# Splitting the modulation of a two-layer backbone: a third in the first stage, the rest as 40 pieces in the first scan

## The chip, the cores and the metric

One Trainium2 chip, of which the kernel uses one core. The metric is device time in microseconds (us) for one execution of the whole program. TensorE (PE) does matrix products, VectorE (DVE), ScalarE (ACT) and GpSimd (POOL) the elementwise work; SyncE (SP), ScalarE and GpSimd issue DMAs on queues of their own. PEld is TensorE's weight load.

## The reference

A backbone of two layers over 256 context rows and 1024 latent rows, all of width 1024, in f32. A conditioning vector for each of the two kinds of rows is turned by one matrix per layer into six vectors of 1024, and these scale, shift and gate the rows:

```python
act_c = jax.nn.silu(c)
act_cc = jax.nn.silu(c_ctx)
for i in range(DEPTH):
    mod_l = (act_c @ w_mod[i] + b_mod[i]).reshape(bsz, 6, 1, d)
    sh1, sc1, ga1, sh2, sc2, ga2 = [mod_l[:, j] for j in range(6)]
    mod_c = (act_cc @ w_mod[i] + b_mod[i]).reshape(6, d)
    p_l = ada_norm(x, g_mix[i], sh1, sc1) @ w_in[i]
    ...
    x = x + ga1 * (jnp.concatenate([ya_l, yb_l, yc_l], axis=-1) @ w_out[i])
    f_l = ada_norm(x, g_ffn[i], sh2, sc2).reshape(bsz * n_lat, d)
    ...
    x = x + ga2 * y[:bsz * n_lat].reshape(bsz, n_lat, d)
```

`ada_norm` is an RMS norm times (1 + scale), plus shift. Only sh1 and sc1, the first 2048 of the 6144 columns, are needed ahead of the input projection; ga1, sh2 and sc2 from the output projection on, ga2 after the experts. Between the projections stand two kinds of attention and a bidirectional state scan over chunks of 64 rows.

## The kernel before

The program runs stages one after the other, with a barrier of all engines between them: the modulation of layer 0, then for each layer the input projection, the attentions, the scan, the output projection and the experts, and at the end a combining stage. Each stage allocates its own tiles, and its work stands in one in-order program per engine, tied by semaphores.

**The first stage** (`modulation_phase`, L192 to L260) computes all 6144 columns of layer 0. SP loads w_mod as eight pieces of 128 x 6144 (L228, 3 MB each) into four buffers. For each piece TensorE multiplies the 128 x 2 conditioning values by twelve chunks of 512 columns (L258). Chunk c writes two rows of PSUM in the column strip 32 (c mod 4), so four chunks share a bank. At the end VectorE adds the bias chunk by chunk (L249) and SP and ScalarE store twelve chunks to DRAM (L217).

**The scan** (`scan_phase`, from L1359) treats the 20 chunks of 64 rows as ten pairs. It has eleven steps: step i prepares pair i ("ahead") and carries the state through pair i - 1 ("behind"). On TensorE a step has: running sums of the decay (`cum`, L1721), the read of the state (`read_x`, L1798 and L1802), `solve` (L1812), transposes (L1742), `update` (L1820), `read_out` (L1833 and L1837), Gram products for either chunk (`gram`, L1754), the decay of the whole chunk by one-column products (`end`, L1729), and then five levels that grow a triangular inverse. A level multiplies (`up`, L1767), VectorE masks the result (L1649, L1653), and TensorE adds to the inverse (`grow`, L1779, L1782, L1785). PSUM has eight banks; banks 4 to 7 are X (with the exponents of `end`), U, the state update and the output. POOL loads the constant tables in layer 0 (L1509 on) and clears a DRAM tensor for the experts in 68 stores of 256 KB (L1529), paced by the steps. SP loads the next pair and, after the first two, the output weights and the router's (L1487 on), for the stage that follows.

**The output projection** (`mix_output_phase`, from L1878) runs over ten tiles of 128 rows in layer 0 and eight in layer 1, pipelined by a fixed order. VectorE and ScalarE normalise the scan's output of tile t + 2 (L2062 on), TensorE transposes tile t + 1 (L2159), multiplies tile t by the output weights (`product`, L2169), transposes the normalised rows of tile t - 1 (L2180) and multiplies them by the router (L2187). In layer 0 the modulation of layer 1 stands in this row as three groups, at tiles 2, 5 and 8: POOL loads 8 MB of w_mod into one buffer (L1972), TensorE does 32 products (`modulate`, L2194), VectorE adds the bias (L2125) and POOL stores.

## Time and profile before

| | |
|---|---|
| median of 3 runs | 4811.72 us (4811.67 to 4816.69) |
| span of the profiled execution | 4811.6 us |
| PE busy, PEld busy | 4062.3 us (84%), 2401.7 us (50%) |
| DVE, ACT, POOL busy | 2163.3 us (45%), 1196.1 us (25%), 506.6 us (11%) |
| DMA | 927.52 MB, 193 GB/s in the mean |

The profile is one execution on the chip. Its span runs from the first to the last instruction, and the page gives no other time for the execution; the span is 0.1 us from the median. A timeline gives an instruction's start from the span's start, its length and, in square brackets, how long its engine had been idle and what ended that. A line that ends in "x32" merges 32 instructions. A product in f32 appears as two records, so 16 products are x32. Shares of busy time are means over stages with different limits; each stage is read by itself.

### The profile page before, as it was taken

To read this page: it belongs to the slowest core of one execution; us is meant where nothing else is said; L and a number is where in the kernel's file an instruction comes from. 1 tells how busy PE (TensorE), PEld (TensorE's weight loads), DVE (VectorE), ACT (ScalarE), POOL (GpSimd) and SP (SyncE) were. 2 spreads that over 40 slices of the span, in tenths; PEclk is the share of its full clock that TensorE was granted. 3 is DMA by queue.
4 is the path that set the end of the run, shared out by engine and by line. 5 is a ranking of instruction groups with operands and counts; after the bars stand their busy time and mean duration, and the time that the engine had idled before them with its cause. 6 is when DMAs were issued, how large, how long until landed. Compare 5 with 4: busy or idle time off the path is not lost. (4 is left out here: it accounts for less than half of the span.)

```text
span 4811.6 us, 90001 instructions
## 1 busy us (share of the span) xinstructions
PE 4062.3 (84%) x38594; PEld 2401.7 (50%) x38594; DVE 2163.3 (45%) x2888; ACT 1196.1 (25%) x1971; POOL 506.6 (11%) x522
## 2 busy tenths in 40 slices
PE   4998979978999795999959879799689979588893
PEld 1443545648888453444424444366588864333341
DVE  1465437755666543111116654477466656301014
ACT  0221126742322110001002211377223322000001
POOL 0232310001000100000003323100000000000001
PEclk7999969989999897999979999899899989799996
DMA  8467441014332765998976674400322223598996
GB/s 333 138 171 208 135 121 30 23 59 134 103 100 85 263 250 215 400 406 355 395 311 187 196 215 135 122 25 18 102 82 65 65 87 144 231 387 359 394 427 235
DMA packets 250854, 927.52 MB, mean 193 GB/s; under 512 B 36916, under 2 KB 100340, under 8 KB 221824
## 3 DMA queue, kind: packets, MB, share of 16 engines
q1 hardware_dynamic: 204312, 751.07, 42.1%
q0 software_dynamic: 28704, 117.20, 8.5%
q10 hardware_dynamic: 17480, 53.95, 2.8%
q8 instruction: 289, 4.73, 0.4%
q14 instruction: 69, 0.57, 0.0%
HBM read 717.07 MB, written 165.77 MB: 183 GB/s over the span
## 5 line engine op out<-in xcount | busy, mean ns | idle before, releaser
L855 PE MATMUL ps<-w,hT 128*128 128x480 f32 (+3 forms) x2240 | 889.1, 557 | 1.4 <-ACT hT L641 1.4
L2693 PE MATMUL ps<-w,xT 128*32 128x512 f32 (+2 forms) x3104 | 674.1, 618 | 69.1 <-DMA w<-in_e_w 64.1
L855 PEld LDWEIGHTS ps<-w,hT 128*128 128x128 f32 x2240 | 436.4, 199 | 433.2 <-issue 409.9
L2636 DVE TENSOR_TENSOR sg<-sg,ps 128x512 f32<-128x512 f32 x46 | 31.6, 688 | 981.0 <-ACT sg L2424 981.0
L2693 PEld LDWEIGHTS ps<-w,xT 128*32 128x32 f32 (+2 forms) x3104 | 240.0, 138 | 464.6 <-issue 451.5
L1167 DVE TENSOR_REDUCE nm<-ps 128x1 f32<-128x1280 f32 (+1 forms) x216 | 295.9, 1370 | 139.7 <-PE ps L1258 139.7
L2693 PE MATMUL ps<-w,hT 128*32 128x512 f32 (+2 forms) x1552 | 324.9, 594 | 3.5 <-ACT hT L2415 3.5
L1258 PE MATMUL ps<-KT,qs 32*128 32x512 f32 (+3 forms) x1200 | 283.7, 590 | 49.1 <-DMA ident<-in_k_ident 23.3
L1125 ACT ACTIVATE work<-ps,nm 128x1280 f32<-128x1280 f32 (+1 forms) x216 | 265.9, 1231 | 97.1 <-DVE nm L1167 92.9
L2169 PE MATMUL ps<-w_out,yT 128*128 128x512 f32 x576 | 256.0, 603 | 14.6 <-ACT yT L2009 14.6
L619 ACT ACTIVATE po<-ps 128x480 f32<-128x480 f32 (+3 forms) x140 | 75.2, 540 | 661.3 <-PE ps L855 656.7
L1767 PE MATMUL ps<-T,G 64*64 64x64 f32 x6400 | 209.6, 221 | 19.9 <-DVE TT L1638 17.2
L1271 PE MATMUL ps<-ident,work 128*128 128x128 f32 x1312 | 216.3, 292 | 6.5 <-ACT work L1132 4.1
L1271 PEld LDWEIGHTS ps<-ident,work 128*128 128x128 f32 x1312 | 141.4, 144 | 149.5 <-issue 71.9
L1132 ACT ACTIVATE work<-ps 128x512 f32<-128x512 f32 (+1 forms) x400 | 193.8, 517 | 88.2 <-PE ps L1271 86.7
L1767 PEld LDWEIGHTS ps<-T,G 64*64 64x64 f32 x6400 | 200.0, 137 | 22.5 <-issue 22.1
L2693 PEld LDWEIGHTS ps<-w,hT 128*32 128x32 f32 (+2 forms) x1552 | 114.4, 134 | 181.0 <-issue 174.4
L2169 PEld LDWEIGHTS ps<-w_out,yT 128*128 128x128 f32 x576 | 109.7, 193 | 150.1 <-issue 134.2
L1560 ACT ACTIVATE T<-ps 128x512 f32<-128x512 f32 x160 | 95.5, 597 | 308.4 <-PE ps L1782 203.4
L1659 DVE STREAM_TRANSPOSE TT<-T 128x512 f32<-128x512 f32 x160 | 113.8, 712 | 117.9 <-ACT T L1560 117.9
L1258 PEld LDWEIGHTS ps<-KT,qs 32*128 32x128 f32 (+1 forms) x1200 | 97.7, 194 | 133.7 <-issue 75.8
L1281 PE MATMUL ps<-work,V 128*64 128x128 f32 x2624 | 162.9, 279 | 1.6 <-ACT work L1132 1.5
(332 smaller groups left out, 5330.6 us busy)
## 6 DMA issues: line engine op xcount, KB each, us to landing
w<-in_e_w SPq DMA_DIRECT2D x192, 2048.0 KB, 20.2
wt<-in_w_mod SPq DMA_DIRECT2D x8, 3072.0 KB, 24.7
w_mod<-in_w_mod POOLq DMA_DIRECT2D x3, 8192.0 KB, 30.3
s_ye<-yo ACTq DMA_DIRECT2D x46, 512.0 KB, 10.7
w<-in_w_in SPq DMA_DIRECT2D x12, 1920.0 KB, 15.7
ra<-s_scan SPq DMA_DIRECT2D x160, 128.0 KB, 2.8
kb<-s_scan SPq DMA_DIRECT2D x160, 128.0 KB, 2.9
s_ye<-zero POOLq DMA_DIRECT2D x68, 256.0 KB, 3.4
```

The source lines that it names most:

```text
L855: mm = pe.matmul(ps[:, c, a - c0:b - c0], hT[i % 2][:, t, :], w[:, c, t, a - c0:b - c0], start=(t == 0), stop=(t == DT - 1))
L1125: act.activation(dst[:, 0:pt.keys], SCORE[n % 2][:, 0:pt.keys], ACT.Exp, bias=nm[:, m:m + 1], accum_out=sums[:, par, m:m + 1]).then_inc(ex ...
L1132: act.activation(dst[:, t * P:(t + n) * P], ps[:, bank, 0:n * P], ACT.Copy).then_inc(pT_done, 1)
L1167: dve.tensor_reduce(nm[:, m:m + 1], SCORE[n % 2][:, 0:pt.keys], AX.X, ALU.max, negate=True).then_inc(max_done, 1)
L1258: mm = pe.matmul(SCORE[n % 2][:, k0:k0 + w], qs[par][at, q, :], KT[at, kb, k0:k0 + w], start=True, stop=True)
L1271: tr = pe.transpose(ps[:, bank, t * P:(t + 1) * P], src[:, (t0 + t) * P:(t0 + t + 1) * P], ident[:])
L1281: mm = pe.matmul(ps[HD * kind:HD * kind + HD, bank, 0:P], V[:, t, v0:v0 + HD], src[:, t * P:(t + 1) * P], start=(t == 0), stop=(t == pt.kt ...
L1560: act.activation(T[:, j], bank(2 + j), ACT.Copy).then_inc(t_done, 1)
L1659: dve.transpose(TT[:, j], T[:, j]).then_inc(tt_done, 1)
L1767: mm = pe.matmul(bank(j)[half[z], h, :], G[par][half[z], j, z, h, C:P], T[half[z], j, h, :], start=True, stop=True)
L2169: mm = pe.matmul(ps[:, PB(t) + c, :], yT[:, q, :], w[:, q, c * 512:(c + 1) * 512], start=(q == 0), stop=(q == DT - 1))
L2693: mm = pe.matmul(ps[lo:hi, bank, :], xs[:, t, lo:hi], w[p % 3][:, t, cols], start=(t == 0), stop=(t == nt - 1), skip_group_check=len(tiles ...
```

## The change

The first stage keeps the first third of layer 0's columns: eight pieces of 128 x 2048, each with a buffer of its own, four products a piece, one bias add of 128 x 512 (over PSUM and a bias tile that were cleared first) and four stores.

The other two thirds of layer 0 and all three of layer 1 (`THIRDS`) are computed in the scan of layer 0, as 5 x 8 = 40 pieces of four products, four to a step, by `modulate(place)`. Place 0 stands behind the second `read_x`, places 1 and 2 between `up` and `grow` of levels 2 and 4, place 3 behind the last level. POOL loads each piece's 1 MB into one of two buffers when the piece two before it is done, and also loads the biases and stores the results. VectorE adds a bias at the start of every second step. The constant tables move behind POOL's fourth load, and the 68 clearing stores are spread between the loads. To free a PSUM bank, X and U share one, and the exponents of `end` go to the bank of the state update, so the second `update` of a step waits for their exponential. To free room in SBUF, the scan of layer 0 loads half of the output weights only.

The output projection loads the other half (2 MB) ahead of the second tile's inputs, and the first product waits for it. Its three groups, with their loads, adds and stores, are gone. The bank and wait changes of the scan hold for layer 1 too, where there are no pieces.

```diff
+MOD_N, MOD_C = 512, 4
+THIRD = MOD_N * MOD_C
+THIRDS = [(0, 1), (0, 2), (1, 0), (1, 1), (1, 2)]
...
-        wt = [sb(f"wt{b}", [P, 6 * D]) for b in range(WB)]
-        bias = sb("bias", [P, NBK, NW])
-        res = sb("res", [P, NBK, NW])
-        cond_in, sig_done, act_done, b_in = sem("cond_in"), sem("sig_done"), sem("act_done"), sem("b_in")
-        w_in = [sem(f"w_in{b}") for b in range(WB)]
-        w_used, added, stored = (sem(n) for n in ("w_used", "added", "stored"))
-        chunk = lambda t, c: t[32 * (c % QC):32 * (c % QC) + 2, c // QC, :]
-
-        def store(eng, first):
-            for c in range(first, NCH, 2):
-                eng.wait_ge(added, c + 1)
-                eng.dma_start(net.mod[0][:, c * NW:(c + 1) * NW], chunk(res, c)).then_inc(stored, 16)
+        wt = [sb(f"wt{n}", [P, THIRD]) for n in range(DT)]
...
                 for n in range(DT):
-                    if n >= WB:
-                        sp.wait_ge(w_used, n - WB + 1)
-                    src = ins["w_mod"][0].rearrange("(p t) n -> p t n", t=DT)[:, n, :]
-                    sp.dma_start(wt[n % WB][:], src).then_inc(w_in[n % WB], 16)
-                store(sp, 0)
+                    src = ins["w_mod"][0].rearrange("(p t) n -> p t n", t=DT)[:, n, 0:THIRD]
+                    sp.dma_start(wt[n][:], src).then_inc(w_in[n], 16)
+                sp.wait_ge(added, 1)
+                for c in range(0, MOD_C, 2):
+                    sp.dma_start(net.mod[0][:, c * MOD_N:(c + 1) * MOD_N], res[strip(c), :]).then_inc(stored, 16)
+                sp.wait_ge(stored, MOD_C * 16)
...
-                dve.wait_ge(b_in, NCH * 16)
-                dve.wait_ge(w_used, DT)
-                for c in range(NCH):
-                    q = slice(32 * (c % QC), 32 * (c % QC) + 2)
-                    dve.tensor_tensor(chunk(res, c), ps[q, c // QC, :], chunk(bias, c), ALU.add).then_inc(added, 1)
+                dve.wait_ge(b_in, MOD_C * 16)
+                dve.wait_ge(summed, 1)
+                dve.tensor_tensor(res[:], ps[:, 0, :], bias[:], ALU.add).then_inc(added, 1)
...
+                    pe.wait_ge(w_in[n], 16)
+                    for c in range(MOD_C):
+                        mm = pe.matmul(ps[strip(c), 0, :], act[:, n, :], wt[n][:, c * MOD_N:(c + 1) * MOD_N],
                                        start=(n == 0), stop=(n == DT - 1))
-                    mm.then_inc(w_used, 1)
+                mm.then_inc(summed, 1)
...
+    MODULATES = layer < DEPTH - 1
+    OWN = DT // 2 if MODULATES else DT
+    FILLERS = len(THIRDS) * DT if MODULATES else 0
+    PER_STEP = FILLERS // PAIRS
+    net.w_out = net.ahead.enter_context(nc.sbuf_tensor(nc_name("w_out"), [P, OWN, D], F32))
...
-        bX, bU, bS, bO = 4, 5, 6, 7
+        bX = bU = 4
+        bM = 5
+        bS = bE = 6
+        bO = 7
...
+                def load_mod(n):
+                    l, third = THIRDS[n // DT]
+                    if n >= 2:
+                        pool.wait_ge(w_mod_used, n - 1)
+                    src = ins["w_mod"][l].rearrange("(p t) n -> p t n", t=DT)[:, n % DT, third * THIRD:(third + 1) * THIRD]
+                    pool.dma_start(w_mod[n % 2][:], src).then_inc(w_mod_in[n % 2], 16)
...
+                if MODULATES:
+                    load_mod(0)
+                    load_mod(1)
+                    pool.memset(bias[:], 0.0).then_inc(bias_clear, 1)
+                    pool.wait_ge(bias_clear, 1)
+                    load_bias(0)
                 if layer == 0:
-                    pool.wait_ge(top_done, PAIR)
+                    load_mod(2)
+                    load_mod(3)
...
+                    pieces = [(b, c) for b in range(min(BLOCKS), NB) for c in range(D // CW)]
+                    cleared = 0
+                    for n in range(4, FILLERS):
+                        load_mod(n)
+                        while cleared * (FILLERS - 4) < len(pieces) * (n - 3):
+                            b, c = pieces[cleared]
                             pool.dma_start(net.ye[b * P:(b + 1) * P, c * CW:(c + 1) * CW], zero[:]
                                            ).then_inc(ye_clear, 16)
-                            pieces += 1
-                    pool.wait_ge(ye_clear, 16 * pieces)
+                            cleared += 1
+                        if n % DT == 1:
+                            g = n // DT - 1
+                            store_mod(g)
+                            load_bias(g + 1)
+                    store_mod(len(THIRDS) - 1)
...
+                    def add_bias(g):
+                        dve.wait_ge(bias_in, 16 * MOD_C * (g + 1))
+                        if g > 0:
+                            dve.wait_ge(mod_stored, 16 * MOD_C * g)
+                        dve.wait_ge(w_mod_used, DT * (g + 1))
+                        dve.tensor_tensor(res[:], ps[:, bM, :], bias[:], ALU.add).then_inc(mod_added, 1)
+
+                    if i > 0 and PER_STEP and i * PER_STEP % DT == 0:
+                        add_bias(i * PER_STEP // DT - 1)
...
+                        if j == 1 and ahead:
+                            pe.wait_ge(end_exp, k)
...
+                    def modulate(place):
+                        if not (ahead and place < PER_STEP):
+                            return
+                        n = i * PER_STEP + place
+                        q = n % DT
+                        pe.wait_ge(w_mod_in[n % 2], 16 * (n // 2 + 1))
+                        if q == 0 and n > 0:
+                            pe.wait_ge(mod_added, n // DT)
+                        for c in range(MOD_C):
+                            mm = pe.matmul(ps[strip(c), bM, :], net.act[:, q, :], w_mod[n % 2][:, c * MOD_N:(c + 1) * MOD_N],
+                                           start=(q == 0), stop=(q == DT - 1))
+                        mm.then_inc(w_mod_used, 1)
...
                     if behind:
                         read_x(1)
+                    modulate(0)
                     if ahead:
...
                         for j in range(PAIR):
                             up(l, j)
+                        if l in (2, 4):
+                            modulate(l // 2)
                         for j in range(PAIR):
                             grow(l, j)
+                    modulate(3)
...
                 sp.dma_start(ident[:], ins["k_ident"]).then_inc(ident_in, 16)
+                if OWN < DT:
+                    src = ins["w_out"][layer].rearrange("(t p) n -> p t n", p=P)
+                    sp.dma_start(w_rest[:], src[:, OWN:, :]).then_inc(rest_in, 16)
                 load_y(1)
...
-                def load_group(g):
-                    cols = slice(g * QC * NW, (g + 1) * QC * NW)
-                    src = ins["w_mod"][layer + 1].rearrange("(p t) n -> p t n", t=DT)[:, :, cols]
-                    pool.dma_start(w_mod[:], src).then_inc(w_mod_in, 16)
...
-                for g in range(1, len(GROUP_AT)):
-                    pool.wait_ge(mod_ps, g)
-                    load_group(g)
...
-                    if t - 1 in GROUP_AT:
-                        add_bias(GROUP_AT.index(t - 1))
...
+                    if t == 0 and OWN < DT:
+                        pe.wait_ge(rest_in, 16)
...
-                def modulate(g):
-                    pe.wait_ge(w_mod_in, 16 * (g + 1))
-                    for q in range(DT):
-                        for c in range(QC):
-                            mm = pe.matmul(ps[strip(c), FB + 1, :], net.act[:, q, :], w_mod[:, q, c * NW:(c + 1) * NW],
-                                           start=(q == 0), stop=(q == DT - 1))
-                    mm.then_inc(mod_ps, 1)
...
-                    if t in GROUP_AT:
-                        modulate(GROUP_AT.index(t))
```

On TensorE, in the scan of layer 0, this stood from the first Gram product of a step to the product of the second level (names: `kbc` and `rac` are the transposed decayed keys and queries, `X`, `T`, `Ym`, `TT` the parts of the inverse, `G` the Gram matrices):

```order
L1754 MATMUL ps<-rac_1,kbc 128x128 x16
L1812 MATMUL ps<-X,inv_1 64x64 x16
L1729 MATMUL ps<-ones,lw 64x1 x32
L1754 MATMUL ps<-rac_1,kbc 128x128 x16
L1820 MATMUL ps<-vu_1,kbt_1 64x64 x16
L1833 MATMUL ps<-state,rac_1 64x64 x16
L1837 MATMUL ps<-vu_1,G_1 64x64 x16
L1767 MATMUL ps<-T,G_1 64x64 x32
L1779 MATMUL ps<-Ym_1,TT_1 64x64 x32
L1767 MATMUL ps<-T,G_1 64x64 x32
```

And this stands there now, with a piece (`w_mod_1`, `act`) at places 0 and 1:

```order
L1916 MATMUL ps<-w_mod_1,act 2x512 x4
L1817 MATMUL ps<-rac_1,kbc 128x128 x16
L1875 MATMUL ps<-X,inv_1 64x64 x16
L1792 MATMUL ps<-ones,lw 64x1 x32
L1817 MATMUL ps<-rac_1,kbc 128x128 x16
L1885 MATMUL ps<-vu_1,kbt_1 64x64 x16
L1898 MATMUL ps<-state,rac_1 64x64 x16
L1902 MATMUL ps<-vu_1,G_1 64x64 x16
L1830 MATMUL ps<-T,G_1 64x64 x32
L1842 MATMUL ps<-Ym_1,TT_1 64x64 x32
L1830 MATMUL ps<-T,G_1 64x64 x32
L1916 MATMUL ps<-w_mod_1,act 2x512 x4
```

Every step has four such rows of L1916; the order of the others is the same.

On SP's queue, at the start of the output projection of layer 0, this stood behind the first tile's state outputs (`y_1<-s_yd`), from its gate and bias on:

```order
L1935 DMA gb_1<-s_gb 128x1024
L1938 DMA y_1<-s_y 128x512
L1949 DMA ident<-in_k_ident 128x128
L1931 DMA y_1<-s_yd 128x512
L1932 DMA y_1<-s_yd 128x512
L1935 DMA gb_1<-s_gb 128x1024
```

And now:

```order
L2014 DMA gb_1<-s_gb 128x1024
L2017 DMA y_1<-s_y 128x512
L2028 DMA ident<-in_k_ident 128x128
L2031 DMA w_rest<-in_w_out 128x4x1024
L2010 DMA y_1<-s_yd 128x512
L2011 DMA y_1<-s_yd 128x512
L2014 DMA gb_1<-s_gb 128x1024
```

The second half of the output weights stands ahead of all loads of the second tile.

On POOL's queue, in the scan of layer 0, the last table, the cleared tile and the clearing stores (`s_ye<-zero`) now alternate with the pieces' loads:

```order
L1566 DMA t_room_row<-in_k_room 32x32
L1569 MEMSET zero 128x512
L1526 DMA w_mod_1<-in_w_mod 128x2048
L1577 DMA s_ye<-zero 128x512 x2
L1526 DMA w_mod_1<-in_w_mod 128x2048
L1577 DMA s_ye<-zero 128x512 x2
```

The 68 stores stood in one row behind the cleared tile before.

## Rows read from the trace of the kernel before

**Rows 1.** The page's head: the span.
```profile
span 4811.6 us, 90001 instructions
```

**Rows 2.** Timeline of the first stage: start, length, engine, line, [idle <- what ended it].
```profile
11.85 4.09 PE L258 MATMUL ps<-wt,act 128*2 128x512 f32 x24 [11.85 <-DMA wt<-in_w_mod]
...
63.91 2.76 PE L258 MATMUL ps<-wt,act 128*2 128x512 f32 x24 [1.99 <-DMA wt<-in_w_mod]
...
66.81 8.58 DVE L249 TENSOR_TENSOR res<-ps,bias 2x512 f32<-2x512 f32 x12 [63.30 <-PE ps L258]
...
77.51 0.37 SPq L381 DMA_DIRECT2D x<-in_ctx  x1
```

**Rows 3.** Window at the start of layer 0's output projection; clock, DMA share, GB/s last.
```profile
1600.00:1608.00 8.00, 1.94 (x8) 1.57 (x8) 4.51 (x8) 1.46 (x2) 5.93 (x12) 0.50 1.04 408
```

**Rows 4.** TensorE's timeline in layer 0's output projection, and the modulation products by their tile.
```profile
1613.31 16.73 PE L2169 MATMUL ps<-w_out,yT 128*128 128x512 f32 x32 [5.56 <-ACT yT L2009]
...
1651.50 13.98 PE L2169 MATMUL ps<-w_out,yT 128*128 128x512 f32 x32
...
1669.37 7.05 PE L2194 MATMUL ps<-w_mod,act 128*2 128x512 f32 x64
1676.35 14.00 PE L2169 MATMUL ps<-w_out,yT 128*128 128x512 f32 x32
...
L2194 PE MATMUL ps<-w_mod,act x192: 591/592/593, 1669.4 to 1796.7; 128*2 128x512 f32 x192
```

**Rows 5.** TensorE's timeline in layer 1's output projection: first and third product.
```profile
3974.51 15.45 PE L2169 MATMUL ps<-w_out,yT 128*128 128x512 f32 x32 [6.86 <-ACT yT L2009]
...
4009.74 13.98 PE L2169 MATMUL ps<-w_out,yT 128*128 128x512 f32 x32
```

**Rows 6.** Timeline, start of layer 0's output projection: first load; second tile's first work.
```profile
1592.43 0.35 SPq L1931 DMA_DIRECT2D y<-s_yd  x1
...
1608.01 0.69 DVE L2062 TENSOR_TENSOR y<-y 128x512 f32<-128x512 f32 x1 [2.46 <-DMA y<-s_yd]
```

**Rows 7.** TensorE's timeline in one scan step of layer 0, and part of the last.
```profile
1277.26 2.06 PE L1754 MATMUL ps<-rac,kbc 64*128 64x128 f32 x32
...
1283.19 2.77 PE L1754 MATMUL ps<-rac,kbc 64*128 64x128 f32 x32 [1.16 <-DVE TT L1638]
1285.89 1.97 PE L1820 MATMUL ps<-vu,kbt 128*64 128x64 f32 x32
...
1288.88 1.15 PE L1837 MATMUL ps<-vu,G 128*64 128x64 f32 x32
1289.96 2.08 PE L1767 MATMUL ps<-T,G 64*64 64x64 f32 x64
1291.94 2.08 PE L1779 MATMUL ps<-Ym,TT 64*64 64x64 f32 x64
...
1296.04 2.08 PE L1782 MATMUL ps<-Ym,TT 64*64 64x64 f32 x64 [0.15 <-DVE Ym L1653]
...
1312.67 1.99 PE L1721 MATMUL ps<-lw,tri 64*128 64x512 f32 x8 [0.89 <-DVE inv L1664]
...
1541.43 2.06 PE L1754 MATMUL ps<-rac,kbc 64*128 64x128 f32 x32 [1.15 <-DVE TT L1638]
1543.41 1.15 PE L1820 MATMUL ps<-vu,kbt 128*64 128x64 f32 x32
```

**Rows 8.** TensorE's timeline in step 0 of that scan: the first Gram.
```profile
1064.20 2.06 PE L1754 MATMUL ps<-rac,kbc 64*128 64x128 f32 x32 [1.41 <-DVE kbc L1629]
```

**Rows 9.** VectorE's timeline at the start of the step after: the first scaling.
```profile
1314.97 1.22 DVE L1623 TENSOR_TENSOR rat<-ra,rat 128x1024 f32<-128x1024 f32 x1 [2.44 <-ACT rat L1545]
```

**Rows 10.** The three 8 MB loads of layer 0's output projection, from issue to landing.
```profile
DMA to landing us min/median/max: 30.3/30.3/45.9
```

**Rows 11.** Windows of the scan: first and last of nine; granted clock third from last.
```profile
1100.00:1150.00 50.00, 45.78 (x1149) 41.32 (x1147) 31.25 (x39) 14.90 (x22) 13.32 (x25) 0.97 0.43 115
...
1500.00:1550.00 50.00, 45.37 (x1189) 41.00 (x1186) 31.76 (x40) 15.64 (x23) 3.19 (x6) 1.00 0.28 82
```

107 lines of the change are left out of this document (50 added, 57 removed).

## Prediction

> **What bounds the kernel now.** I read the page first, then, stage by stage, the timeline of the three places that the change touches, the chain of waits at each, and the windows for DMA. The span is 4811.6 us [rows 1], against a median of 4811.72 us of the three timed runs (4811.67 to 4816.69). So nothing worth counting lies around the span, and I take the sum from 4811.7.
>
> The first stage is a DMA wait and a tail. TensorE gets its first row of weights at 11.85 us and its eighth at 63.91 us, each time "<-DMA wt<-in_w_mod" [rows 2]: the reader is to see seven gaps of (63.91 - 11.85) / 7 = 7.44 us for 3 MB each. After it stand twelve adds on VectorE (8.58 us for twelve, so 0.72 each, ending at 75.39) and their stores. The next stage issues its first load at 77.51. No engine of that stage can start before.
>
> The output projection of layer 0 is bound by TensorE. From its third tile on, one piece of matmul follows the other with no idle worth naming, and the modulation groups stand in that row: group 0 starts at 1669.37, the next tile's product at 1676.35, so 6.98 us each [rows 4]. Three groups there are (192 records, 64 a group). In the trace an f32 product is two records, since a group is 8 x 4 products; so one of the new pieces (4 products) is 8 records and 6.98 / 8 = 0.87 us when pieces stand in a row. One record lasts 592 ns [rows 4], and eight take 872: the four column strips do run beside each other.
>
> In the scan a step takes 51.6 us (the second Gram starts at 1283.19 and, five steps later, at 1541.43). TensorE works through it with short waits for VectorE: 0.15 us ahead of the growth of the inverse, 1.16 ahead of the second Gram, 0.89 ahead of the next step's sums [rows 7]. It is in a chain with VectorE and ScalarE, so what is put in front of a waited-for matmul costs its whole length.
>
> **The first stage.** The bytes fall to a third, so a landing takes 7.44 / 3 = 2.48 us. The flow began at 11.85 - 7.44 = 4.41, and all eight loads can be issued at once, so the last is in at 4.41 + 8 x 2.48 = 24.25. Then come one piece (between 1.03 us at full clock and about twice that at half: 1.5), one add instead of twelve (0.72, with its wait 0.85), the stretch from the last add to the next stage's first load (77.51 - 75.39 = 2.12 [rows 2]) and 0.3 for a second store per queue: 29.0 us. Gain 48.5. Rows of 8 KB may stream worse than rows of 24 KB: an 8 MB load with 8 KB rows took 30.3 us at best [rows 10], beside other traffic; with that rate the last row is in at about 32, and the gain is 41. Should the tail shrink too, it is 50. I take 47.5, near the first stage's own rate, since that row is for the same weights with nothing beside it. The memsets and the bias loads (4 instead of 12) lie under the weight loads.
>
> **The output projection.** What goes: 3 x 6.98 = 20.9 us of TensorE time in an unbroken row. Their DVE adds and their loads go too. The first 8 MB load no longer crowds the opening: from the first to the third product it took 1651.50 - 1613.31 = 38.19 us, against 4009.74 - 3974.51 = 35.23 in layer 1, which has no groups [rows 4, 5]. Gain 3.0.
> What comes: 2 MB of the output weights on SP's queue, ahead of the second tile's y loads, with a wait of the first product for them. That wait is not what ends last; the second tile's y is. ScalarE's copy for the first product is queued behind work on that tile, which starts at 1608.01, "<-DMA y<-s_yd", 15.6 us after the stage's first load [rows 6], and product 0 follows 5.3 us later. The DMA is full there: 408 GB/s from 1600 to 1608 [rows 3]. 2.1 MB at that rate is 5.1 us. Bounds: 0, if the 2 MB only take the room that the absent 8 MB load leaves; 10.2, if the POOL queue's broadcasts get as many bytes in between. I take 5.5, near the plain rate.
> Together -20.9 - 3.0 + 5.5 = -18.4 us, between -24 and -13.
>
> **The scan of layer 0.** Forty pieces, four to a step. Each is four products of another tile shape (128 rows x 32 columns). A change of shape costs something: 32 records of 128*64 hold the next shape up for 1289.96 - 1288.88 = 1.08 us, while 64 records followed by their own shape take 1291.94 - 1289.96 = 1.98, 0.031 each [rows 7]. So a switch is about 1.08 - 32 x 0.031 = 0.09 us.
> The Trainium skill says in "TensorEngine Tiling (Array Packing)", Key Properties: "Changing tiling mode (not just tile) drains the TensorE". The row agrees with it and prices it at 0.09. Were a switch free, the sum below would be 22.2 instead of 27.7, and the time 4768.
> Place 0, ahead of the first Gram [rows 7]: no wait there, and a switch stood there already; 0.87 + 0.09 = 0.96.
> Places 1 and 2, between the product of level 2 (4) and its growth: two new switches, 0.15 us of waiting used up: 0.87 + 0.18 - 0.15 = 0.90 each. The copies on ScalarE and transposes on VectorE behind the growth move by the same amount, so later waits don't give it back.
> Place 3, after the last growth: there TensorE waits 0.89 us for VectorE's sum anyway. 0.87 + 0.18 less that, taken as 0.1; if this cover were gone it is 1.05 a step.
> A step: 0.96 + 2 x 0.90 + 0.1 = 2.86; nine of them 25.7. In step 0 place 0 lies in a wait of 1.41 us [rows 8], so that step costs 1.9. Sum 27.7 us. Bounds: 22 with free switches; 39 if a lone piece costs its whole latency (0.44 + 0.59 + 0.18 = 1.2) at three places and 0.3 at the fourth.
> The five bias adds on VectorE stand ahead of a wait of 2.44 us for ScalarE's exponentials [rows 9]; behind them is the scaling that waits for those anyway. Nothing, and if that cover is gone 0.7 x 5 = 3.5.
> The wait for the exponential ahead of the second update: ScalarE takes it during the second Gram, which alone is 2.1 to 2.8 us. Nothing. One bank for X and U: the copies that free it were waited for before. Nothing; this holds for layer 1's scan too.
> POOL: the first two loads (2 MB) share the DMA with the scan's opening loads, 0.5 us (0 to 2). The constant tables now come behind the fourth load, nothing waits for them before the experts. Zeroing and stores are spread between loads. A load is issued when the piece two before it is done. The shortest lead is from place 1 to place 3: 1312.67 - 0.89 - 1296.04 = 15.7 us [rows 7], plus the pieces. 1 MB must land within that; 8 MB took 30.3 [rows 10]; an eighth of that is 3.8, with the time of a completion on top.
>
> **Sum.** 4811.7 - 47.5 - 18.4 + 27.7 + 0.5 = 4774.0 us.
>
> **The clock.** In the step shown the second Gram takes 2.77 us and the update behind it 1.97, against 2.06 and 1.15 in the last step [rows 7], which ran at the upper level of 2.4 GHz throughout; the longer ones lie partly at 1.2 GHz, behind a stretch of one-column matmuls and a wait. Of nine windows of 50 us the granted clock reads 0.97 in the first and 1.00 in the last alone [rows 11], so such a stretch, 1.5 us dear, comes about once a step, eight times in all. The pieces stand elsewhere in the step, so I leave it. If they spared all of them it is 12 us less; if each step met one more, some 15 more.
>
> **Rivals.**
> 1. The pieces keep the clock up in the scan: 4774 - 12 = 4762. For it: place 0 puts dense work ahead of the quiet stretch. Against it: the quiet stretch itself is unchanged.
> 2. The DMA gives less back: weights of the first stage at the slower rate (+6.5), y of the second tile 10.2 late (+4.7), some latency of the pieces (+3): 4788. For it: DMA is full at the opening of the output projection [rows 3], and the 8 MB loads were slow [rows 10].
> 3. Slower than before: the loads of the pieces land late, on POOL's single queue behind two zeroing stores of 256 KB each, beside the scan's own loads. TensorE then stands at place 3 with the whole next step queued behind it. Break-even: the gain left is 37.7 us, so 3.8 a step, reached when a load takes 15.7 + 0.9 + 3.8 = 20.4 us. At 30.3 us, what an 8 MB load takes, some 14 a step are lost: about 4910. Against it: these loads are an eighth as large, and the scan's DMA is far from full.
> 4. The change moves work but not the end: the input projection would wait for its own weights as long as before, so that the first stage's gain is given back, and the other two cancel: 4811.7 - 18.4 + 28.2, about 4821. Against it: its first loads are issued only after the first stage's end.
>
> **How the numbers follow.** Forecast 0.66, own range 4764 to 4784; rival 1 0.10; rival 2 0.17; rival 3 0.05; rival 4 0.02. Predicted 4774. Leaving out rivals 3 and 4 and a little at either end, the range is 4758 to 4792. A measurement of this kernel tells 0.2%, about 10 us, from no change. Faster: the forecast and rivals 1 and 2, less a little for a sum of bad ends: 0.91. Within: 0.03, slower: 0.06.
>
> **What would show it.** In the profile of the changed kernel: the input projection's first load at 28 to 31 us; TensorE's eight-record pieces some 0.9 apart from their followers, with a scan step of about 54.5 instead of 51.6 us, and no wait of TensorE for the weights of a piece; the sum of the scan's opening unchanged; in the output projection no group, the period of layer 1 from tile to tile throughout, 35.23 / 2 = 17.6 us [rows 5], and product 0 some 26 us after the stage's first load. I am wrong if a piece waits for its DMA, if a step grows by more than 4 us or less than 2, if the first stage ends after 36 us, or if the first product of the output projection comes before 21 us or after 31.

## The result, and the profile after

The changed kernel takes 4792.1 us (median of 18 runs, 4784.7 to 4808.3), the kernel before beside it 4811.7 (18 runs): ratio 0.9965, 95% interval 0.9956 to 0.9973. It is faster by 19.6 us, about half of the 37.7 forecast, and 0.1 us above the range of 4758 to 4792. The sign was right, the size wrong. The profile after:

```profile
span 4792.9 us, 90059 instructions
```

The span is cut where a stage issues its first load, as in [rows 2, 6]; the output projection ends at GpSimd's first memset of the experts' stage (1830.39 before, 1809.92 after).

| stage | before, us | after, us | difference | forecast |
|---|---|---|---|---|
| first stage | 77.5 | 28.4 | -49.1 | -47.5 |
| input projection and attention, layer 0 | 958.0 | 955.7 | -2.3 | 0 |
| scan, layer 0 | 556.9 | 602.5 | +45.6 | +28.2 |
| output projection, layer 0 | 238.0 | 223.2 | -14.7 | -18.4 |
| all that follows | 2981.2 | 2983.0 | +1.8 | 0 |

The two misses are the scan, by 17.4 us, and the output projection, by 3.7. The first stage went as told. Its end, in order of time (start, length, engine, line, operation, tiles, and in brackets the idle time before with what ended it):

```profile
23.86 1.04 PE L261 MATMUL ps<-wt,act 128*2 128x512 f32 x8 [1.43 <-DMA wt<-in_w_mod]
25.04 0.69 DVE L252 TENSOR_TENSOR res<-ps,bias 128x512 f32<-128x512 f32 x1 [21.80 <-PE ps L261]
28.44 0.37 SPq L384 DMA_DIRECT2D x<-in_ctx  x1
```

The last weights are in at 23.9 us (24.25 forecast), one add stands where [rows 2] had twelve, and the next stage's first load goes out at 28.44.

The output projection of the changed kernel, VectorE's second tile and TensorE's first products, the stage's first load being at 1586.68:

```profile
1611.33 0.69 DVE L2116 TENSOR_TENSOR y<-y 128x512 f32<-128x512 f32 x1 [12.55 <-DMA y<-s_yd]
1616.64 5.64 PE L2217 MATMUL ps<-w_out,yT 128*128 128x512 f32 x8 [15.65 <-ACT yT L2063]
1622.12 3.60 PE L2217 MATMUL ps<-w_rest,yT 128*128 128x512 f32 x8
```

The second tile's y is there 24.7 us after the stage began, against 15.6 in [rows 6], and product 0 starts at 30.0 against 20.9: 9.1 us later, where 5.5 were forecast. These 3.6 us are the whole miss of this stage, so the groups' removal gave what it should.

In the scan a step (from one first sum to the next) takes 57.1 us on average from the second to the tenth, 51.8 before. The mean hides steps from 53.9 to 62.6 us. Two windows of the changed kernel, each one step (length, busy us and records of PE, PEld, DVE, ACT, POOL, then granted clock, DMA share, GB/s):

```profile
1107.78:1161.68 53.90, 50.09 (x1237) 42.17 (x1233) 32.70 (x41) 15.64 (x23) 9.91 (x19) 1.00 0.59 184
1161.68:1224.29 62.61, 55.05 (x1236) 46.07 (x1232) 31.98 (x40) 15.64 (x23) 6.39 (x12) 0.89 0.54 162
```

The first is shorter than the forecast 54.5; the second, with the same work for TensorE, is 8.7 us longer, and its granted clock is 0.89. Here is the end of the second on TensorE:

```profile
1208.65 1.04 PE L1916 MATMUL ps<-w_mod,act 128*2 128x512 f32 x8
1209.62 0.32 PE L1845 MATMUL ps<-Ym,TT 64*64 64x64 f32 x3
1211.39 1.97 PE L1845 MATMUL ps<-Ym,TT 64*64 64x64 f32 x61 [1.44 <-issue]
1213.19 2.03 PE L1830 MATMUL ps<-T,G 64*64 64x64 f32 x64
1215.38 0.33 PE L1848 MATMUL ps<-TT,Ym 64*64 64x64 f32 x2 [0.15 <-DVE Ym L1707]
1218.97 3.57 PE L1848 MATMUL ps<-TT,Ym 64*64 64x64 f32 x62 [3.27 <-issue]
1222.48 1.89 PE L1916 MATMUL ps<-w_mod,act 128*2 128x512 f32 x8
1224.29 2.14 PE L1784 MATMUL ps<-lw,tri 64*128 64x512 f32 x8
```

TensorE stops in the middle of a row of equal products, after 3 of 64 and after 2 of 64, and the reason is "issue": it waits for nothing that a semaphore shows. After the longer stop the 62 products take 3.57 us where 64 take 2.08, and a piece 1.89 where it takes 1.04: the granted clock has fallen. Just before, GpSimd had issued a load of a piece and two clearing stores:

```profile
1210.02 0.54 POOL L1526 DMA_DIRECT2D w_mod<-in_w_mod  x1 [8.72 <-PE ps L1916]
1210.55 1.07 POOL L1577 DMA_DIRECT2D s_ye<-zero  x2
```

The DMA view says what was late. Of its queues, q8 carries instructions (289 packets, 4.73 MB in the execution, 16 KB a packet), q0 what GpSimd issues, q1 what SP issues. The seven microseconds from 1209 to 1216, then the one from 1216 to 1217 (packets, MB, share of the 16 engines):

```profile
q0 software_dynamic: 249, 1.42, 66.7%
q1 hardware_dynamic: 68, 0.10, 5.5%
...
q0 software_dynamic: 64, 0.18, 45.8%
q8 instruction: 1, 0.02, 6.1%
```

From 1209 to 1216 no packet of instructions came; the next came as the load and the stores ran out, and TensorE went on behind it. The same kind of stretch in the kernel before, from 1299 to 1300, 1300 to 1304 and 1304 to 1305:

```profile
q1 hardware_dynamic: 118, 0.20, 89.7%
q8 instruction: 1, 0.02, 6.2%
...
q1 hardware_dynamic: 366, 0.59, 57.6%
...
q1 hardware_dynamic: 64, 0.10, 29.7%
q8 instruction: 1, 0.02, 5.9%
```

A packet came every 4 to 5 us there, and TensorE did not stop. The Trainium skill says in "Runtime: NRT & Kernel Launch", Instruction fetch mechanics, that each engine refills its instructions in blocks of 16 KiB over a DMA queue of its own, and that the cost of crossing a block is "mostly hidden". The trace agrees on the block; hidden it was in steps 1 to 10 before, and not always in steps with a piece's load under way.

In the scan of the changed kernel the waits of TensorE put down to "issue" are 15, 18.6 us together; before they are 2, 3.0 us, both in step 0, where the 4 MB load of the output weights ran (issued at 1084.4, landed 13.8 us later; the stops end at 1093.0 and 1099.0):

```profile
PE ps L1782 <- issue: 3.0, 2, 1.6
```

Such waits are called stops from here on. Two things in the traces tie them to the packets of q8. Counted over all of TensorE's records (products, weight loads and those of its sequencer), any two stops of a kernel lie a multiple of 256 records apart, to within one, as if each packet brought 256. And each of the 15 ends 1.0 to 1.5 us after such a packet has ended. The 164 stops in the first scans of all the kernels in the table below keep to both, with 1.0 to 1.8 us.

### The profile page after: what moved, and what is told of

Read it like the earlier page. It is cut to its first block and busy times, and to the rows that moved or that the text cites. A ratio compares the mean times of both kernels' runs of the same rounds, so it can differ in the third digit from the quotient of the medians.

```text
span 4792.9 us, 90059 instructions
## 1 busy us (share of the span) xinstructions
PE 4060.6 (85%) x38594; PEld 2398.5 (50%) x38594; DVE 2157.7 (45%) x2881; ACT 1195.4 (25%) x1971; POOL 532.3 (11%) x575
## 3 DMA queue, kind: packets, MB, share of 16 engines
q0 software_dynamic: 31856, 134.05, 10.2%
q8 instruction: 289, 4.73, 0.4%
## 5 line engine op out<-in xcount | busy, mean ns | idle before, releaser
L2217 PE MATMUL ps<-w_out,yT 128*128 128x512 f32 x416 | 188.0, 605 | 22.8 <-ACT yT L2063 22.8
L1845 PE MATMUL ps<-Ym,TT 64*64 64x64 f32 x3840 | 126.0, 220 | 34.7 <-DVE Ym L1707 29.9
```

The source lines that it names most:

```text
L1845: mm = pe.matmul(o, TT[half[z], j, h, :], Ym[half[z], j, h, :], start=False, stop=True, skip_group_check=True)
L2217: mm = pe.matmul(ps[:, PB(t) + c, :], yT[:, q, :], w_rows(q)[:, c * 512:(c + 1) * 512], start=(q == 0), stop=(q == DT - 1))
```

## The experiments

Theory A: packets of TensorE's instructions are held up on the DMA engines behind the loads of the pieces, and behind those and the clearing stores together. Rivals: the pieces themselves cost all of it (B), the granted clock (C), stores alone (D), the size of the rows (P). Where pieces are left out the later layers get other modulation rows, so only the first scan is compared. It is read from each kernel's own profile; a step is the mean from the second first sum to the tenth. One execution stands for each scan. The kernels "stores after the landing" and "the same, half of w_out later" have the same code in the scan and differ by 1.4 us and by 7 against 13 stops; all that follows the first output projection takes from 2975 to 2990 us in the kernels that compute every piece. So differences of a few us are not read.

| kernel | first scan, us | step, us | stops: number, us | whole kernel, us (ratio to before, 95%) |
|---|---|---|---|---|
| before | 556.9 | 51.8 | 2, 3.0 | 4811.7 |
| after | 602.5 | 57.1 | 15, 18.6 | 4792.1 (0.9956 to 0.9973) |
| no loads | 576.1 | 53.8 | 0 | not compared |
| loads, narrow products | 593.3 | 55.6 | 18, 29.5 | not compared |
| other places | 617.6 | 58.4 | 32, 45.8 | 4807.5 (0.9980 to 1.0002) |
| stores last | 614.3 | 54.9 | 14, 15.6 | 4805.3 (0.9978 to 1.0006) |
| rows of 2 KB | 593.4 | 55.9 | 10, 9.8 | 4784.0 (0.9904 to 0.9946) |
| stores after the landing | 588.1 | 55.2 | 7, 7.4 | 4771.0 (0.9893 to 0.9923) |
| the same, half of w_out later | 589.5 | 55.5 | 13, 12.3 | 4769.8 (0.9890 to 0.9922) |
| the same, other places | 590.8 | 55.8 | 24, 28.2 | 4786.6 (0.9930 to 0.9962) |
| quarters in a chain | 714.8 | 69.1 | 9, 9.0 | 4894.2 (1.0149 to 1.0194) |
| quarters, other places | 723.1 | 69.6 | 5, 3.9 | 4905.6 (1.0158 to 1.0215) |
| 2 KB, stores after landing | 584.5 | 54.4 | 5, 4.8 | 4771.1 (0.9891 to 0.9918) |
| halves in a chain | 593.8 | 55.3 | 10, 8.0 | 4785.6 (0.9915 to 0.9944) |

**No loads.**
```diff
                     if n >= 2:
-                        pool.wait_ge(w_mod_used, n - 1)
+                        return
...
-                        pe.wait_ge(w_mod_in[n % 2], 16 * (n // 2 + 1))
+                        pe.wait_ge(w_mod_in[n % 2], 16)
```


> Only the first two of the 40 pieces of w_mod in the scan are loaded; the other 38 pieces multiply what lies in the two buffers, so 38 MB less are moved and the modulation rows of the layers beyond the first third are not those of the weights. The 40 runs of products, the bias loads, the stores and the clearing stores stay. The first scan took 602.5 us in the changed kernel and 556.9 before. Theory A (TensorE's stops inside its runs of 64 x 64 products, 16.4 us in 13 stops, come from instructions that are late behind the 1 MB loads on the DMA engines): the stops go, the scan takes 580 to 588 us, about 27 more than before. Rival B (the pieces themselves, their switches of shape and their order cost all of the 45.6 us): the stops or their time stay, 598 to 604 us. Rival C (the granted clock, not the supply): scan between 585 and 602 with the clock of the stretches the same as now.

Scan 576.1 us and not one stop. So of the 45.6 us the pieces cost 19.2. The other 26.4 are the loads with the clearing stores beside them, for this run moves the stores too: with no load to wait for, GpSimd issues them in five bursts of 11 to 15, and such a burst stops nothing. Rivals B and C fall (C wanted 585 us or more). The pieces were cheaper than theory A had them (27). Two steps of this kernel by windows, then one of the kernel before:

```profile
1216.39:1270.72 54.33, 51.14 (x1236) 43.34 (x1232) 32.64 (x41) 15.65 (x23) 12.05 (x23) 0.97 0.45 144
1163.37:1216.39 53.02, 49.57 (x1236) 41.86 (x1232) 31.96 (x40) 15.65 (x23) 0.00 (x0) 1.00 0.27 72
```
```profile
1261.28:1312.67 51.39, 47.37 (x1200) 42.88 (x1201) 31.96 (x40) 15.65 (x23) 3.19 (x6) 0.97 0.35 105
```

At the same granted clock of 0.97 these two are 54.33 - 51.39 = 2.94 us apart, near the forecast's 2.86, but it is a dear pair: the six such steps of this kernel take 54.12 us on average and the seven before 51.75, 2.4 apart. Two of the eight steps here run at 1.00 throughout and take 53.0. Before, the mean of the steps is 51.84, here 53.84: 2.0 a step. That the pieces keep the clock up is not shown: the second scan has no pieces and the same code in the changed kernel and in the run "stores after the landing", and none of its eight steps runs at 1.00 in the one, four (50.5 us each) in the other. A piece stands 0.97 us ahead of what follows it at three places (two of them here, with the row behind each):

```profile
1179.35 1.04 PE L1916 MATMUL ps<-w_mod,act 128*2 128x512 f32 x8
1180.32 2.06 PE L1817 MATMUL ps<-rac,kbc 64*128 64x128 f32 x32
...
1198.03 1.04 PE L1916 MATMUL ps<-w_mod,act 128*2 128x512 f32 x8
1199.00 2.08 PE L1845 MATMUL ps<-Ym,TT 64*64 64x64 f32 x64
```

Where the 26.4 us went: the stretch from the second first sum to the tenth, in the changed kernel and in this one.

```profile
1053.21:1509.93 456.72, 415.90 (x9860) 349.02 (x9857) 259.26 (x324) 125.22 (x184) 65.73 (x125) 0.96 0.58 179
```
```profile
1055.57:1486.29 430.72, 405.71 (x9861) 343.46 (x9857) 258.46 (x324) 125.17 (x184) 46.09 (x88) 0.98 0.35 106
```

The first is 26.0 us longer. The 13 stops in it are 16.4 us, and TensorE is busy 10.2 us longer with the same number of records, at a granted clock of 0.96 against 0.98. By an estimate 0.02 of 431 us, some 9 us, of those are the clock's. Stops and longer products together are 26.6, so they cover it.

**Loads, narrow products.**
```diff
-  mm = pe.matmul(ps[strip(c), bM, :], net.act[:, q, :], w_mod[n % 2][:, c * MOD_N:(c + 1) * MOD_N],
+  mm = pe.matmul(ps[strip(c), bM, 0:1], net.act[:, q, :], w_mod[n % 2][:, c * MOD_N:c * MOD_N + 1],
...
```


> All 40 loads stay with their waits, but each of the four products of a piece is one column wide where it was 512, so TensorE spends some 0.2 us on a piece; the modulation rows beyond the first third are left uncomputed but for one column of each strip. Theory A (loads hold up the supply of instructions): the stops inside the 64 x 64 products stay, 10 us or more, and the scan takes 570 to 580 us, against 556.9 before and 602.5 with whole pieces. Rival B (the pieces' own time and switches): no stops, scan 557 to 566 us.

The waits of TensorE by line in this kernel's scan (total us, times, longest):

```profile
PE ps L1848 <- issue: 13.0, 5, 3.0
PE ps L1845 <- issue: 10.7, 6, 3.3
PE ps L1830 <- issue: 5.1, 6, 1.6
```

With almost no work of the pieces left the scan still takes 36.4 us more than before, 29.5 of it in 18 stops, more than the theory expected (13 to 23 us longer). The stops come with the loads, and the products of the pieces are not needed for them. That they rise when the pieces shrink is what one would see if a piece gives the instructions time to arrive; that was not measured by itself.

**Stores last.** All clearing stores stand behind the fortieth load.
```diff
-                        while cleared * (FILLERS - 4) < len(pieces) * (n - 3):
-                            ...
+                    for b, c in pieces:
+                        pool.dma_start(net.ye[b * P:(b + 1) * P, c * CW:(c + 1) * CW], zero[:]).then_inc(ye_clear, 16)
...
```


> The clearing stores of the routed rows stand behind all 40 loads on GpSimd's queue, where two or three stood behind each load. Theory A1 (the loads alone hold up the instructions): stops stay in the steps that only load, about as many (10 to 17 us), scan 598 to 604 us. Theory A2 (loads and stores together do): the steps in which only loads run have no stops of over 0.5 us, the stops gather in the last step, where all stores are issued, and the scan takes 585 to 595 us. Rival B (pieces): 602 us with the same stops.

For the steps the second form of theory A nearly holds: from 1090 to 1490 us, where loads run alone, there are six stops of 0.2 to 0.6 us (it allowed 0.5), and a step is 54.9 us, 1.1 more than without loads and 2.2 less than in the changed kernel. So most of the cost comes where loads and stores are under way together. For the scan none of the forecasts held: 614.3. The stores, 68 of them at once, fall on the last step and its output, 25 us longer than in the changed kernel (102.3 us from the last first sum to the stage's end, 76.8 there), with stops of up to 3.9 us. The window at its end:

```profile
1507.00:1597.00 90.00, 58.76 (x1498) 52.02 (x1496) 31.55 (x42) 15.17 (x25) 39.32 (x74) 0.90 0.67 236
```

GpSimd is issuing for 39 us of it and the DMA engines are at 0.67. Here stores without loads of pieces were enough for stops, with 68 issued in a row; the bursts of 11 to 15 in the run without loads were not.

**Other places.** The first piece behind the decay ends, the third a level earlier, where TensorE waits.
```diff
-                    modulate(0)
                     if ahead:
                         gram(0)
...
                     if ahead:
                         end()
+                    modulate(0)
+                    if ahead:
                         gram(1)
...
-                        if l in (2, 4):
-                            modulate(l // 2)
+                        if l in (2, 3):
+                            modulate(l - 1)
```


> The pieces of a step stand where TensorE waits in the trace: the first behind the decay ends and ahead of the second half's gram (it waits 1.16 us there in the kernel before), the second behind the third level's first products (l=2, as now), the third behind the fourth level's (l=3, a wait of 1.5 us there), the fourth as now. Loads and stores are unchanged. Theory A and the price list of places: 0.9 us less for the first piece and some 0.6 for the third in each of ten steps, so the scan is 12 to 18 us shorter than 602.5 with the stops unchanged, and the kernel 12 to 18 us under the changed kernel's 4792.1. Rival B (a switch of shape costs wherever it stands): scan within 4 us of 602.5.

A miss for both: 15 us longer instead of 12 to 18 shorter, with 32 stops:

```profile
PE ps L1845 <- issue: 22.5, 13, 3.1
PE ps L1830 <- issue: 18.3, 12, 2.5
```

What the places save is eaten by 27 us more of stops. Two pieces now stand close together, so two loads with their stores do too, and the run of products from the fourth level to the end has no piece left in it. Which of the two makes the stops was not told apart.

**Rows of 2 KB.**
```diff
-  pool.dma_start(w_mod[n % 2][:], src).then_inc(w_mod_in[n % 2], 16)
+  for c in range(MOD_C):
+      cols = slice(c * MOD_N, (c + 1) * MOD_N)
+      pool.dma_start(w_mod[n % 2][:, cols], src[:, cols]).then_inc(w_mod_in[n % 2], 16)
...
```


> Each 1 MB load of w_mod is four loads of 256 KB with rows of 2 KB where it had rows of 8 KB; places, clearing stores and products are as in the changed kernel. Rival P (what holds up TensorE's instructions is the size of the packets ahead of them): stops fall from 15 to under 6, scan 585 to 595 us. Theory A2 (it is how much loads and stores ask of the DMA engines at once): the same bytes at the same time, so stops stay at 12 to 30 us and the scan at 598 to 612 us.

Between the two: the scan is that of P (593.4), the stops are not (10; P wanted under 6, A 12 or more). Smaller rows, with the same bytes at the same time, take about half of the stops' time away. In the trace the load's packets of 8 KB (0.37 us each, the median) are gone, and packets of 4 KB (0.16 us) stand in their place. The Trainium skill says in "DMA: Bandwidth & Descriptors", Queues, rings and completion order, that a DMA engine takes turns among its queues packet by packet; by that an instruction packet waits less behind short ones, and the run agrees in direction, 9.8 against 18.6 us.

**Stores after the landing.** One line ahead of the clearing stores of a load:
```diff
+                        pool.wait_ge(w_mod_in[n % 2], 16 * (n // 2 + 1))
                         while cleared * (FILLERS - 4) < len(pieces) * (n - 3):
```


> One wait more on GpSimd's queue: the two clearing stores behind a load of w_mod are issued once that load has landed (some 5 us), so a load and a clearing store are never under way together. Nothing else differs from the changed kernel. Theory A2 (loads and stores together hold up the instructions): stops in the steps after the first fall under 4 us, a step takes 54 to 55.3 us (it took 54.9 where only loads ran, 53.7 without loads, 57.1 now), the scan 583 to 590 us against 602.5, and the kernel 12 to 20 us under the changed kernel's 4792.1, so 4772 to 4780. Rival D (stores hold them up by themselves as soon as the pieces fill TensorE's waits): stops stay at 10 us or more, scan 597 to 605. Rival E (the wait delays the next load so that a piece waits for w_mod): waits for w_mod in the trace, scan over 600.

588.1 us in the scan, steps of 55.2, and the kernel 4771.0: 21 us under the changed kernel, from one wait on an idle queue. Stops went from 18.6 to 7.4 us, of which 3.7 stand behind step 0 (theory A2: under 4). D falls, and so does E, as no piece waits for its weights. The scan accounts for 14 of the 21 us; the rest is within what single executions differ by. The longest stop that is left stands where one stood. The same row of products in the changed kernel, then in this one:

```profile
1279.36 1.64 PE L1848 MATMUL ps<-TT,Ym 64*64 64x64 f32 x25 [2.46 <-issue]
```
```profile
1279.53 0.97 PE L1849 MATMUL ps<-TT,Ym 64*64 64x64 f32 x25 [2.48 <-issue]
```

Both stop with 25 of the 64 products left: a fixed point of the program, where by the count of records one packet of instructions ends and the next begins. Whether it is a stop depends on when the next packet comes.

**The same, and half of the output weights later.** Behind the second tile's y on SP's queue, with TensorE's wait at the fifth product.
```diff
+                load_y(1)
                 if OWN < DT:
                     ...
                     sp.dma_start(w_rest[:], src[:, OWN:, :]).then_inc(rest_in, 16)
-                load_y(1)
...
+                            if t == 0 and c == 0 and q == OWN:
+                                pe.wait_ge(rest_in, 16)
```


> As the run before it in the list, and the second 2 MB half of the output projection's weights is loaded behind the second tile's y where it was ahead of it; TensorE waits for it at the fifth of the eight products of the first tile, where it waited ahead of all. Theory (the late second tile is what the output projection's opening lost): the second tile's y lands 5 to 10 us earlier, the projection's first product starts 26 us or less after the stage's first load (30.0 now, 20.9 before), and the stage takes 215 to 220 us against 223.2; kernel 4 to 8 us below the run with the wait alone. Rival (the half then lands too late and product 0 waits as long): stage within 2 us of 223.

The opening in this kernel (the stage's first load at 1575.77):

```profile
1591.49 0.69 DVE L2117 TENSOR_TENSOR y<-y 128x512 f32<-128x512 f32 x1 [3.46 <-DMA y<-s_yd]
1596.79 6.58 PE L2218 MATMUL ps<-w_out,yT 128*128 128x512 f32 x8 [6.55 <-ACT yT L2064]
1603.56 3.70 PE L2218 MATMUL ps<-w_rest,yT 128*128 128x512 f32 x8 [0.19 <-DMA w_rest<-in_w_out]
```

The second tile is there at 15.7 us and product 0 starts at 21.0, as before the change; for the half TensorE waits 0.19 us. The stage takes 215.7 us against 223.2. So the order on SP's queue was the whole of the opening's loss. The kernel as a whole, 4769.8, cannot be told from 4771.0 (4 to 8 less were expected): the runs of both spread over 9 and more us, and its scan had 13 stops to the other's 7, with the same code there.

**The same, other places.** The edits of the last run and of the other places together.

> Both edits of the run before it, and the first piece of a step behind the decay ends, the third behind the fourth level's first products, as in the run of the other places, which was 15 us longer in the scan with 45 us of stops. If those stops came from loads and stores together, they go here, and the places then save what TensorE waited there: 0.9 and some 0.6 us in each step, scan 570 to 580 us. If the places bring the stops by themselves (denser runs of 64 x 64 products, loads closer together or beside the step's own loads), the scan is 590 us or more.

590.8 us: the second case, by a little. 24 stops and 28.2 us of them, and yet a scan as long as with the pieces at their first places, so by these two profiles the places save some 15 us and the stops take them. The profiles flatter the places: this one is of the fastest of four executions, 19 us under their median, the other of the slowest of five. The kernel's 4786.6 is worse than 4769.8. That the denser order needs its instructions sooner than they come is the likely reading, not a measured one.

**Quarters in a chain, with either places.**
```diff
+  for c in range(MOD_C):
+      cols = slice(c * MOD_N, (c + 1) * MOD_N)
+      if c > 0:
+          pool.wait_ge(w_mod_in[n % 2], 16 * (MOD_C * (n // 2) + c))
+      pool.dma_start(w_mod[n % 2][:, cols], src[:, cols]).then_inc(w_mod_in[n % 2], 16)
...
```


> Each 1 MB load of w_mod is four loads of 256 KB, and each is issued once the one before it has landed, the two clearing stores behind the last; so at most 256 KB of a load and two stores lie ahead of a packet of TensorE's instructions. The second half of the output projection's weights is loaded behind the second tile's y. Theory A (packets of instructions wait on the DMA engines behind the bytes issued at once): stops under 4 us in all after the first step, scan 576 to 583 us (576.1 with no loads, 588.1 with whole loads and the stores after them), kernel 4756 to 4765. Rival F (the loads cost by their bytes alone, whatever is issued at once): scan 586 to 592, kernel 4767 to 4773.

> The same, with the first piece of a step behind the decay ends and the third behind the fourth level's first products. Theory A and the prices of the places: 0.9 and some 0.6 us less in each step and no stops, scan 565 to 575 us, kernel 8 to 14 us under the run with quarters alone. Rival G (denser runs of 64 x 64 products stop for instructions even so): stops of 10 us or more, and a scan within 5 us of the run with quarters alone, or over it.

Both far off: 714.8 and 723.1 us. The chain itself was sized wrongly. TensorE's waits for a piece in the kernel with the first places, and GpSimd's issues of one load's last two quarters, its stores and the next load:

```profile
PE ps L1921 <- DMA w_mod<-in_w_mod: 89.7, 19, 9.0
```
```profile
1247.88 0.54 POOL L1530 DMA_DIRECT2D w_mod<-in_w_mod  x1 [4.21 <-DMA w_mod<-in_w_mod]
1251.10 0.54 POOL L1530 DMA_DIRECT2D w_mod<-in_w_mod  x1 [2.68 <-DMA w_mod<-in_w_mod]
1254.38 1.08 POOL L1582 DMA_DIRECT2D s_ye<-zero  x2 [2.75 <-DMA w_mod<-in_w_mod]
1255.45 0.54 POOL L1530 DMA_DIRECT2D w_mod<-in_w_mod  x1
```

These quarters take 3.2 to 4.8 us from issue to issue (the first of this load took 8.2), a load with its stores about 17 on average, and a step is four loads, 69 us: GpSimd's chain bounds it. This is the third rival of the prediction made real, by the rate of a chain and not by one late load. That fewer stops came (9.0 and 3.9 us) proves little, as TensorE was slower anyway.

**Rows of 2 KB, stores after the landing, half later.** The edits of three runs above.

> Each load of w_mod is four loads of 256 KB with rows of 2 KB, issued at once, the two clearing stores behind their landing, and the second half of the output projection's weights behind the second tile's y: the edits of the run with rows of 2 KB (10 stops, scan 593.4) and of the run with the stores after the landing and the later half (13 stops, scan 589.5) together. Theory P+A2 (packets of instructions wait behind both: the rows of 8 KB and the stores): stops under 5 us, scan 578 to 586, kernel 4756 to 4766. Rival (one of the two was noise of the run, each gives what the other gives): scan 587 to 593, kernel 4766 to 4776.

584.5 us, 5 stops, 4.8 us, so the scan lies in the range of theory P+A2, though only 3.6 and 5.0 us under the runs with whole loads; it is 8.4 us from the scan with no loads. The kernel's 4771.1 does not: it wanted 4756 to 4766. The ratio to its own runs of before, 0.9904, is that of the two runs with whole loads (0.9908 and 0.9906), so the scan's 4 us do not show in the time.

**Halves in a chain.** Two loads of 512 KB each, the second behind the first.

> Each load is two of 512 KB with rows of 4 KB, the second issued once the first has landed, the stores behind the second, the later half of the output projection's weights as before it in the list. In the run with quarters a chain of four took 17 us for a load where a piece comes every 13.6, so pieces waited 90 us in all for w_mod. Theory: a chain of two takes 9 to 11 us, no piece waits, stops under 8 us, scan 580 to 588 us, kernel 4760 to 4768. Rival: two landings still keep some pieces waiting (over 5 us in all), scan 590 or more.

Neither: no piece waited, yet the scan took 593.8. Its step is 55.3; the first sums of step 1 come 74.3 us after the scan's start, against 69.1 in the changed kernel, and the step after them takes 59.9. So some 5 us of it lie in the opening. That GpSimd has four loads and the tables to issue one behind the other there is a likely reason, not a measured one; the rest was not followed.

## Why the prediction was right and wrong

- **First stage: right.** -49.1 against -47.5, inside its bounds of 41 to 50; the rate of the old weights held with rows of 8 KB.
- **Output projection: the term that was mis-sized is the second half of the weights, 5.5 for 9.1 us.** The mechanism was the one named, the second tile's y behind 2 MB on SP's queue. The bytes were charged at the DMA's full rate; the later y was nearer the upper bound of 10.2, which counted as many bytes of GpSimd's queue in between, and from 1587 to 1612 that queue did move 4.19 MB beside SP's 4.84. Put behind the y, the same half cost nothing.
- **Scan, price of the pieces: about right place by place, too dear in sum.** A piece with its switches took 0.97 us, where 0.96 (place 0) and 1.05 (places 1 and 2, before the 0.15 of waiting is taken off) were put down. A step grew by 2.4 us at the same granted clock and by 2.0 over all, where 2.86 were forecast. Step 0 cost nothing, where 1.9 were forecast: step 1 starts 69.1 us into the scan, 69.3 before. In all the pieces cost 19.2 us instead of 27.7. Some of their steps ran at a granted clock of 1.00, as the first rival said, but as the second scan has such steps without pieces, its mechanism is not shown.
- **Scan, the loads of the pieces: the step that failed.** The prediction asked one thing of a load, whether its piece would wait for it, and rightly answered no (1 MB landed in 6.0 us, the median, within a lead of 15.7). It charged 0.5 us for everything else; the loads, with the clearing stores beside them, cost 26.4. It did not ask who else is on the DMA engines: the packets of TensorE's own instructions. The row that told it was in the trace of before: the only stops there stood in step 0, beside the 4 MB load. A sign of being wrong that it named came true, a step longer by more than 4 us (5.3). With the stores apart and short rows 18 of the 26.4 us came back.
- **The split of the 26.4 us:** stops first, 16.4 us behind step 0, and then some 10 us of products that took longer, at a granted clock of 0.96 against 0.98. That the stops bring the lower clock is read from the step at 0.89, where 8.7 us were lost and 4.7 of them in stops; no run shows it by itself.
- **No wait for the tables, for X and U in one bank or for the bias adds** showed in TensorE's waits: as said.
- **Rivals 3 and 4:** no piece waited and nothing was given back. Rival 2 gave nearly the time that was measured, 4788, with the right reason for the output projection and a wrong one for the rest, so that was luck.

Left open: whether the same loads from a hardware queue would hold up instructions as much (not tried; the 4 MB load beside the two stops of before was on SP's queue), how much of the cost is due to loads alone in the changed kernel, and why shrinking or moving the pieces makes more stops.

## What to carry to other kernels

A load that is hidden for its consumer still has a price: on the DMA engines it stands ahead of the packets that bring the instructions, and a run of small products, where a packet lasts some 4 us (4.3 between the two stops shown first), feels it first. Before filling idle DMA time, look in the trace for "issue" waits inside runs of equal instructions, and at the gaps between packets of the instruction queue. Keep loads and stores from being under way together: one wait on an idle queue was worth 21 us, as much as the whole change had given, and order on a queue (first what the next engine waits for, then the rest) cost nothing to mend.

## What was not expected

- A packet of 16 KB of instructions can be over 3 us late on DMA engines whose mean share in that step is 0.54, and behind that stop of 3.27 us the granted clock was down for the next products (64 x 64 products: 62 in 3.57 us against 64 in 2.08).
- Moving pieces into TensorE's own waits made the scan longer by 15 us.
- With the same code and no pieces, none or four of the eight steps of the second scan run at a granted clock of 1.00, the others at 0.97 or 0.93 to 0.94; a step at 1.00 takes 50.5 us there.
- A quarter of a load, 256 KB, takes 3.2 us and more from issue to issue in a chain, so four take longer than one whole load's 6.0.
